# Value tiles cut in halves among the page values, an order of its own for each engine, and four ada slots behind the out slots, in a decoder layer on eight cores

## What was changed

- TensorE, ScalarE and VectorE each get a list of their own for the mixers. The value tiles move from MIDDLE into these lists; each is computed in two halves of four contraction steps (v, vb), with page values, turns and attention scores between.
- The turning of page probabilities (pvt) and the multiplication with the pages (val) are separate items. Pages of values have a semaphore for each half buffer; each half is refilled once its two pages are used. The sample's new values (group 8) take their turned probabilities in o_sb and come before groups 6 and 7.
- The splits of the second value slot and of the four out slots (high and low, 0 to 4) are placed singly; three out slots start on their SSD half ahead of the attention half.
- Ada slots 20 to 23 are loaded among the first up slots, multiplied after the out stage and once x_new is there, gathered in two banks, and summed and copied into modbc during the up stage.
- The SiLU gate of z is computed early, into other memory; the attention result is squared on ScalarE straight from its bank.

The diff at its core:

```diff
@@ -73,21 +73,34 @@
     ("dt", 0), ("x", 0), ("ada", 8), ("ada", 9), ("x", 1), ("own", "q"), ("mod", 4), ("dt_sum", 0), ("ada", 10), ("turn_q", 0), ("dt_sum", 1),
     ("x", 2), ("ada", 11), ("K", 0), ("dt_sum", 2), ("x", 3), ("mod", 5), ("turn_t", 0), ("ada", 12), ("K", 1), ("ada", 13), ("x", 4), ("mod", 6),
     ("ada", 14), ("K", 2), ("x", 5), ("ada", 15), ("conv", 5), ("K", 3), ("own", "C"), ("mod", 7), ("ada", 16), ("K", 4), ("ada", 17),
-    ("own", "z"), ("turn_c", 0), ("mod", 8), ("ada", 18), ("k", 0), ("ada", 19), ("K", 5), ("k", 1), ("mod", 9), ("ada", 20),
-    ("ada", 21), ("K", 6), ("k", 2), ("mod", 10), ("ada", 22), ("ada", 23), ("K", 7), ("k", 3), ("mod", 11), ("new", 0),
-    ("exp", 0), ("v", 0), ("att", 0), ("pv", 0), ("exp", 1), ("v", 1), ("turn_v", 0), ("exp", 2), ("att", 1), ("pv", 1), ("exp", 3), ("exp", 4),
-    ("v", 2), ("att_w", 0), ("att_t", 0), ("turn_v", 1), ("att", 2), ("pv", 2), ("v", 3), ("pv", 3), ("att_w", 1), ("att_t", 1), ("turn_v", 2),
+    ("own", "z"), ("turn_c", 0), ("mod", 8), ("ada", 18), ("k", 0), ("ada", 19), ("K", 5), ("z", 0), ("k", 1), ("mod", 9),
+    ("K", 6), ("k", 2), ("cfm", 0), ("K", 7), ("k", 3), ("near", 0), ("new", 0),
 ]
 
 MIXERS = [
-    ("tok", 0), ("tok", 1), ("att", 3), ("att_w", 2), ("pv", 4), ("tok", 2), ("tok", 3), ("turn_v", 3), ("tok", 4), ("att_w", 3), ("pv", 5), ("att_v", 0),
-    ("att_t", 2), ("z", 0), ("seg", 0), ("att_v", 1), ("att_t", 3), ("decay", 0), ("pv", 6), ("state", 0), ("turn_vs", 0), ("split", 0), ("split", 1),
-    ("low", 0), ("low", 1), ("gain", 0), ("att_v", 2), ("y", 0), ("pv", 7), ("att_v", 3), ("gate", 0), ("pv", 8), ("squares", 0), ("pv", 9), ("o", 0),
-    ("ssd", 0), ("mix", 1), ("split", 2), ("norm", 0), ("split", 3), ("out_s", 0), ("out_s", 1), ("mix", 0), ("low", 2), ("low", 3),
+    ("v", 0), ("pvt", 0), ("vb", 0), ("att", 0), ("val", 0), ("pvt", 1), ("v", 1), ("att", 1), ("turn_v", 0), ("vb", 1), ("val", 1), ("pvt", 2),
+    ("v", 2), ("att_t", 0), ("att", 2), ("turn_v", 1), ("vb", 2), ("val", 2), ("pvt", 3), ("v", 3), ("att_t", 1), ("att", 3), ("turn_v", 2), ("vb", 3),
+    ("val", 3), ("pvt", 4), ("tok", 0), ("tok", 1), ("turn_v", 3), ("tok", 2), ("tok", 3), ("tok", 4), ("val", 4), ("seg", 0), ("pvt", 5), ("state", 0),
+    ("att_v", 0), ("att_t", 2), ("val", 5), ("turn_vs", 0), ("y", 0), ("pvt", 6), ("att_v", 1), ("pvt", 8), ("att_t", 3), ("val", 8), ("att_v", 2), ("val", 6), ("pvt", 7),
+    ("att_v", 3), ("mix", 1), ("val", 7), ("o", 0), ("out_s", 0), ("out_s", 1), ("out_s", 2), ("mix", 0),
 ]
 
+ACT_MIXERS = [
+    ("high", 0), ("exp", 0), ("exp", 1), ("pvt", 0), ("v", 0), ("exp", 2), ("pvt", 1), ("att", 0), ("exp", 3), ("exp", 4), ("v", 1), ("att", 1), ("pvt", 2),
+    ("att_t", 0), ("high", 1), ("v", 2), ("pvt", 3), ("att", 2), ("att_t", 1), ("v", 3), ("pvt", 4), ("att", 3), ("tok", 0), ("tok", 1), ("tok", 2), ("tok", 3),
+    ("tok", 4), ("high", 2), ("decay", 0), ("pvt", 5), ("att_t", 2), ("pvt", 6), ("pvt", 8), ("att_t", 3), ("squares", 0), ("pvt", 7), ("mix", 1), ("high", 3),
+    ("norm", 0), ("high", 4), ("mix", 0),
+]
+
+DVE_MIXERS = [
+    ("low", 0), ("att", 0), ("dsel", 0), ("att", 1), ("turn_v", 0), ("att_w", 0), ("att_w", 1), ("turn_v", 1), ("att", 2), ("low", 1), ("turn_v", 2), ("att", 3), ("att_w", 2),
+    ("tok", 0), ("tok", 1), ("turn_v", 3), ("tok", 2), ("tok", 3), ("tok", 4), ("seg", 0), ("att_w", 3), ("decay", 0), ("state", 0), ("low", 2), ("turn_vs", 0),
+    ("gate", 0), ("gain", 0), ("ssd", 0), ("mix_low", 1), ("o", 0), ("low", 3), ("norm", 0), ("mix", 0), ("mix_low", 0), ("low", 4),
+]
+
 EARLY = (0, 1, 4, 5, 2, 3, 6, 7)
-TAIL = [("out", k) for k in range(4)] + [("up", k) for k in range(16)] + [("down", k) for k in range(16)]
+GATE2 = range(20, 24)
+TAIL = [("out", k) for k in range(4)] + [("ada", j) for j in GATE2] + [("up", k) for k in range(16)] + [("down", k) for k in range(16)]
...
+LOADED = TAIL[:4] + [("up", 0), ("ada", 20), ("up", 1), ("ada", 21), ("ada", 22), ("ada", 23)] + TAIL[10:]
+for item_ in [("ada", j) for j in EARLY] + MIDDLE + MIXERS + LOADED:
     FIRST[item_] = len(STREAM) if slots_of(item_) else len(STREAM) - 1
...
+for t_ in range(4):
+    FIRST["vb", t_] = FIRST["v", t_]
+DENSE = [i for i in MIDDLE + MIXERS + TAIL if i[0] in ("own", "x", "k", "v", "out", "up", "down")]
...
-                act.wait_ge(S("pages_used"), 2 * GROUPS)
+                act.wait_ge(S("values_used"), 2 * GROUPS - 2 * (HIGH[s] == 2))
...
+        def gate_part(n):
+
+            return (part, vmask)[n]
+
         def next_slots(item):
 
-            k = DENSE.index(item) + 1 if item else 0
-            if item == ("out", 2):
+            if item == ("out", 2) or item[0] == "ada":
                 return []
+            k = DENSE.index(item) + 1
             if item in (("out", 0), ("out", 1)):
                 k += AHEAD
             elif item and item[0] in ("out", "up", "down"):
                 k += AHEAD - 1
             elif item and item[0] == "v":
-
-                k += 1
-                if item[1]:
-                    return []
+                return []
             return [] if k >= len(DENSE) else [FIRST[DENSE[k]] + i for i in range(len(slots_of(DENSE[k])))]
 
...
-                    sp.wait_ge(S("o_ps"), 1)
+                    sp.wait_ge(S("values_used"), 2 * GROUPS)
...
-                if g >= 2:
+                if 2 <= g < GROUPS + 2:
                     pool.wait_ge(S("pages_used"), g - 1)
                 src = a["pages_k"] if g < GROUPS else a["pages_v"]
                 for q in range(IP):
                     page = g % GROUPS * IP + q
+                    if g >= GROUPS + 2 and q % 2 == 0:
+                        pool.wait_ge(S("values_used"), 2 * (g - 2 - GROUPS) + q // 2 + 1)
+                    loaded = S(f"pages_loaded{g % 2}") if g < GROUPS else S(f"values_loaded{g % 2}{q // 2}")
                     pool.indirect_dma_start(pages[:, g % 2, q * TP:(q + 1) * TP], None, src,
-                                            bass.IndirectOffsetOnAxis(idx[:, page:page + 1], 0))\
-                        .then_inc(S(f"pages_loaded{g % 2}"), 16)
+                                            bass.IndirectOffsetOnAxis(idx[:, page:page + 1], 0)).then_inc(loaded, 16)
...
+            def feat_tile(item, w, c0, m, fs=range(KT)):
+
+                n = PROJ.index(item)
+                b0, b1 = pair(item) if fs[0] == 0 else (bk[2 * (n % 2)], bk[2 * (n % 2) + 1])
+                for f in fs:
...
-                turned(pe, ("pv", g))
-                if g < GROUPS:
-                    pe.wait_ge(S(f"pages_loaded{g % 2}"), 16 * IP * (GROUPS // 2 + g // 2 + 1))
-                else:
+                turned(pe, ("pvt", g))
+                if g == GROUPS:
                     turned(pe, ("turn_vs", 0))
                 for q in range(IP if g < GROUPS else 1):
+                    if g < GROUPS and q % 2 == 0:
+                        pe.wait_ge(S(f"values_loaded{g % 2}{q // 2}"), 32 * (g // 2 + 1))
                     for h in range(H):
                         m = P if g < GROUPS else DT
                         v_ = pages[:, g % 2, q * TP + h * VD:q * TP + (h + 1) * VD] if g < GROUPS else vs[:, h * VD:(h + 1) * VD]
-                        ins = mm(bk[6][32 * h:32 * h + 32, 0:VD], pT[0:m, g % 2, q * P + 32 * h:q * P + 32 * h + 32], v_,
-                                 start=(g == 0 and q == 0), stop=(g == GROUPS))
-                ins.then_inc(S("pages_used") if g < GROUPS else S("o_ps"), 1)
+                        p_ = pT[:, g % 2, q * P + 32 * h:q * P + 32 * h + 32] if g < GROUPS else o_sb[0:DT, 32 * h:32 * h + 32]
+                        ins = mm(bk[6][32 * h:32 * h + 32, 0:VD], p_, v_, start=(g == 0 and q == 0), stop=(g == GROUPS - 1 and q == IP - 1))
+                    if g < GROUPS and q % 2 == 1:
+                        ins.then_inc(S("values_used"), 1)
+                if g == GROUPS:
+                    ins.then_inc(S("new_used"), 1)
...
-                elif kind in ("x", "k", "v"):
+                elif kind == "v":
+                    feat_tile(item, parts(pe, FIRST[item]), n % 2 * P, P, range(0, KT // 2))
+                elif kind in ("x", "k", "vb"):
                     s = FIRST[item]
-                    ins = feat_tile(item, parts(pe, s), n % 2 * P, P)
+                    if kind == "vb":
+                        ins = feat_tile(("v", n), parts(pe, s), n % 2 * P, P, range(KT // 2, KT))
+                    else:
+                        ins = feat_tile(item, parts(pe, s), n % 2 * P, P)
...
-                elif kind == "pv":
-
-                    if n <= GROUPS:
-                        pe.wait_ge(S("exp_done"), n // 2 + 1 if n < GROUPS else 5)
-                        b = turn_bank(item)
-                        if n < GROUPS:
-                            for q in range(IP):
-                                ins = tr(b[:, q * P:(q + 1) * P], sc[:, (IP * n + q) * P:(IP * n + q + 1) * P], ident)
-                        else:
```

(103 more changed lines are left out.)

27 lines of the change are left out of this document (12 added, 15 removed).

## The program it belongs to

```python
sh1, sc1, ga1, sh2, sc2, ga2 = split(silu(c) @ w_ada + b_ada, 6)
h = rmsnorm(x, g_mix) * (1 + sc1) + sh1
q, k, v, z, xbc, dt = split(h @ w_in)
o = attend(q, k, v)                 # 4 heads x 2 halves; the sample: 32 pages and 8 new rows
att = rmsnorm(o[0] - lam * o[1]) * subln_g * (1 - lam_init)
ssd = ssd_branch(silu(conv(xbc)), z, dt, state)     # gated, normalised
x = x + ga1 * (concat(att, ssd) @ w_out)
h2 = rmsnorm(x, g_ffn) * (1 + sc2) + sh2
x = x + ga2 * (relu(h2 @ w_up) ** 2 @ w_down)
y = rmsnorm(x, g_final)
# outputs: y, k, v, the last convolution rows and the final states
```

## Baseline

| | before |
|---|---|
| time, median of 3 runs | 386.31 us (385.2 to 386.93) |
| the profiled execution's own time | 386.43 us |
| its span, slowest core (core 7) | 384.9 us; the other cores 375.0 to 381.1 us |
| granted TensorE clock | 0.918 on core 7, 0.930 to 0.943 on the others |
| busy: TensorE / VectorE / ScalarE / GpSimd | 334.1 / 225.0 / 176.5 / 80.3 us |
| moved by DMA | 98.49 MB, mean 256 GB/s |

### One profiled run, no edit

How to read it: one execution, slowest core, us unless ns; L and a number is a source line. 1 busy time by engine, 2 the same in 40 slices (tenths; PEclk the granted TensorE clock), 3 DMA queues, 4 the chain that set the end, 5 groups by cost and what they waited for, 6 DMA issues and landing times.

```text
span 384.9 us, 7557 instructions; the slowest of 8 cores (375.0 to 384.9 us)
## 1 busy us (share of the span) xinstructions
PE 334.1 (87%) x2862; PEld 274.9 (71%) x2862; DVE 225.0 (58%) x340; ACT 176.5 (46%) x239; POOL 80.3 (21%) x86
## 2 busy tenths in 40 slices
PE   2865889999998979999999579948769999999992
PEld 0722568977764677768889457638659999999992
DVE  2136384878776443135321703666969888789862
ACT  1414254425358334135533315136075888696731
POOL 1000285004454505441035530200001000000000
PEclk9976579999999989999999955988959999999999
DMA  7999999996998998997245951650907999999900
GB/s 180 320 335 352 316 313 285 311 336 238 330 303 253 332 322 291 303 347 283 100 119 177 283 177 38 217 221 14 406 18 237 358 318 337 338 343 339 411 3 31
DMA packets 18582, 98.49 MB, mean 256 GB/s; under 512 B 3735, under 2 KB 3996, under 8 KB 9076
## 3 DMA queue, kind: packets, MB, share of 16 engines
q1 hardware_dynamic: 12708, 79.98, 61.9%
q0 software_dynamic: 5840, 18.04, 15.2%
HBM read 96.87 MB, written 1.14 MB: 255 GB/s over the span
## 4 chain that ended last, share of the span: by engine, by line
PE 61%; DVE 14%; DMA 11%; issue 6%; ACT 4%; SPq 1%; POOL 1%; DVEq 1%; ACTq 0%; POOLq 0%
PE bank L542 26%; PE bank L534 9%; DMA ring<-in_weights 9%; PE bank L535 8%; DVE ring_r L329 4%; PE bank L478 4%; DMA pages<-in_pages_v,idx 3%; ACT arena L826 2%; PE bank L563 2%; PE bank L652 2%; PE bank L512 1%; PE bank L741 1%; PE bank L695 1%; ACT high_r L320 1%; PE bank L704 1%
## 5 line engine op out<-in xcount | busy, mean ns | idle before, releaser
L534 PE MATMUL bank<-arena_r,high_r 128*128 128x260 f32 x224 | 60.7, 292 | 5.1 <-DVE ring_r L329 5.1
L542 PE MATMUL bank<-ring_r,arena_r 128*72 128x256 f32 (+1 forms) x216 | 62.1, 287 | 0.0
L446 POOL DMA_INDIRECT pages<-in_pages_k,idx x32 | 38.7, 1211 | 99.8 <-PE bank L652 57.7
L535 PE MATMUL bank<-arena_r,high_r 128*128 128x260 f32 x224 | 59.2, 286 | 0.0
L542 PE MATMUL bank<-high_r,arena_r 128*72 128x256 f32 (+1 forms) x304 | 56.5, 287 | 2.7 <-DVE arena_r L1136 2.6
L534 PEld LDWEIGHTS bank<-arena_r,high_r 128*128 128x128 f32 x224 | 43.0, 192 | 10.8 <-issue 10.8
L826 ACT ACTIVATE arena<-bank 128x260 f32<-128x260 f32 (+8 forms) x54 | 23.8, 474 | 56.1 <-PE bank L535 24.9
L329 DVE TENSOR_TENSOR ring_r<-ring,high_r 128x2048 fp32r<-128x2048 f32 x17 | 38.8, 2291 | 16.8 <-ACT high_r L320 16.8
L826 ACT ACTIVATE arena<-arena 128x523 f32<-128x523 f32 (+6 forms) x44 | 25.2, 585 | 43.6 <-DVE arena L1391 19.9
L446 POOL DMA_INDIRECT pages<-in_pages_v,idx x32 | 32.0, 1001 | 57.6 <-PE bank L563 41.4
L542 PEld LDWEIGHTS bank<-high_r,arena_r 128*72 128x72 f32 (+1 forms) x304 | 40.4, 147 | 4.1 <-issue 4.1
(11 more groups left out here) (258 smaller groups left out, 588.6 us busy)
## 6 DMA issues: line engine op xcount, KB each, us to landing
ring<-in_weights SPq DMA_DIRECT2D x56, 1024.0 KB, 11.5
arena<-in_weights SPq DMA_DIRECT2D x12, 1024.0 KB, 10.0
vtk<-in_weights SPq DMA_DIRECT2D x4, 1024.0 KB, 16.3
arena<-in_x_feat SPq DMA_DIRECT2D x2, 1040.0 KB, 9.0
arena<-in_gains SPq DMA_DIRECT2D x2, 288.0 KB
pages<-in_pages_k,idx POOLq DMA_INDIRECT x32, 9.7
pages<-in_pages_v,idx POOLq DMA_INDIRECT x32, 5.9
near<-bias_table POOLq DMA_DIRECT2D x2, 192.0 KB, 9.6
```

The source lines that it names most:

```text
L446: pool.indirect_dma_start(pages[:, g % 2, q * TP:(q + 1) * TP], None, src, bass.IndirectOffsetOnAxis(idx[:, page:page + 1], 0))\
L534: mm(b0[0:m, 0:HF], w_[:, f, c0:c0 + m], x[:, f, 0:HF], start=st, stop=en)
L535: ins = mm(b1[0:m, 0:HF], w_[:, f, c0:c0 + m], x[:, f, HF:T], start=st, stop=en)
L542: ins = mm(out, x_[:, f, m0:m0 + m], w_[:, j, :], start=start and j == 0 and k == 0, stop=stop and j == len(fs) - 1 and k == 2)
```

## On the chip

Faster: a run takes 3.1% less time than it did.

| | before | the change |
|---|---|---|
| time, median | 385.86 us (385.2 to 386.93, 4 runs) | 373.84 us (371.66 to 376.07, 4 runs) |
| ratio to before | | 0.9686, 95% interval 0.9623 to 0.9750 |
| span of the profiled execution | 384.9 us on core 7, the others 375.0 to 381.1 | 372.7 us on core 1, the others 360.2 to 372.5 |
| DMA | 98.49 MB, mean 256 GB/s | 98.49 MB, mean 264 GB/s |

What follows compares the result with a forecast made beforehand. The prediction took TensorE to bound the kernel where the change acts. Gains of 6 + 7.5 + 3 + 4 = 20.5 us, less 3 us and 3 us given back, left 14.5 us: 372 us, range 362 to 383 us.

Steps and rivals of the forecast that it cites:

- the tighter order: In the new engine orders, with exponentials right ahead of the first page values: 3 us given back.
- The page wait and its clock: Before 225 us, 6.1 us without matmuls should close; the clock should then not fall, worth 7.5 us more.
- The clock term: Behind the gap before 225 us: 15 us at a granted clock of 0.51 is about 7.5 us at full clock.
- The ada term: Main matmuls of four ada slots, 3.9 us without bias products, move into the 5.0 us wait ahead of the up stage.
- The output tiles: From 265 to 284 us: three of four output tiles no longer wait for splits, 3 us taken from idle time and clock.
- The transfers: Four more slots, 12.7 us of transfer, lie behind the out slots; up and down stages live on their lead: 3 us back.

## Looking back

### Why the prediction came out near, and where its steps missed

The prediction was 372 us, with TensorE named as the bound, 6 us for a closed wait for value pages, 7.5 us for the clock behind it, 3 us for earlier splits of the output weights and 4 us for the ada products in an idle place, less 3 us for the tighter order and 3 us for transfers. Measured were 373.84 us, ratio 0.9686. That the total is near is in part luck: terms that missed cancel.

Below, the mixers' stretch runs from the scores of the new tokens to the first matmul that combines the sample's attention, which stands behind the last page values; the output stretch runs from there to the first matmul of the up stage. The full change was also measured a second time, on another chip than the runs of its single parts, with a ratio of 0.9773.

**The main cause.** The mixers' new order makes the gain. With it alone, and ada slots 20 to 23 left among the key tiles, the ratio to before was 0.9746 (0.9653 to 0.9839); the ada part alone gave 0.9942 (0.9902 to 0.9982). On that same chip the full change with value pages refilled as a whole had 0.9755, and with up slots 0 and 1 split first 0.9761 (the two near-copies of the full change below), so nothing shows there that the ada part adds to the new order.

In that order the largest single piece that the runs isolate is that VectorE and ScalarE split the out slots early. Putting these splits back late into the full change lengthened the mixers' stretch to 77.0 us, against 71.0 and 69.1 us in the two near-copies (medians of the cores, same chip). In one core's trace 2.9 us of it are a wait for gated SSD rows behind the splits, and 2.4 us a wait for ScalarE, whose copies then stand ahead of the sample's probabilities; the kernel before had no such second wait. In the kernel before, the early splits of out slots 0 and 1 alone gave 0.65% (ratio 0.9935, 0.9892 to 0.9979): by the medians the way to the up stage became 3.4 us shorter, and TensorE's wait for VectorE at the sample's combination fell from 2.7 to 0.6 us on every core.

The second piece is the wait for value pages. Before, core 0 took 74.2 us for the mixers' stretch with TensorE idle for 8.3 us, of which 4.1 us were for pages and 2.7 us for VectorE's copy at the sample's combination. In the change it took 68.4 us with 4.1 us idle, none of it for pages and 0.6 us for the copy. No run took the page wait away alone, so its own share of the gain is open.

**What bounds the kernel: half right.** TensorE was called the bound. In the part that gains, the chain before ran through VectorE: 4.47 us of splits and 1.15 us of a gain row ahead of the gated SSD rows, then four more splits from 255.4 to 264.3 us. Such a chain can be read off before the change. The prediction named only two waits of TensorE, 4.9 us for pages and 5.0 us for the normalised rows. In TensorE's list VectorE's lateness stands as 2.7 us at the sample's combination and 0.9 us at the turn of the SSD rows, because TensorE did other work meanwhile. The Trainium skill, "VectorE: DVE Perf Modes", section on the TRN2 errata, gives (N+151)/0.96 ns for a float32 tensor_tensor, 2291 ns for 2048 elements. The trace agrees: by kind of split and core the means are 2278 to 2292 ns before and 2278 to 2294 ns after. So the splits were moved, not shortened.

**The page wait and its clock: the step that was mis-sized.** 13.5 us were expected from the closed wait and the clock behind it; from slowest core to slowest core the mixers' stretch gave 4.9 us, 80.2 to 75.3 us. TensorE's busy time in it fell from 71.30 to 69.05 us, so the clock gave at most 2.3 us where 7.5 us were expected; the other 2.6 us are less idle time. The clock term was read from one core. Before, the mean clock of this stretch was 0.89 on cores 4 and 7 but 0.95 to 1.00 on the other six, which took 71.9 to 74.2 us; the long spell of low clock was the trouble of two cores.

Nor is the page wait shown to bring that spell on. Before, core 6 waited 4.4 us for pages and took 74.0 us at a mean clock of 0.95, core 4 waited 4.8 us and took 79.9 us at 0.89. With value pages refilled as a whole, one core had no page wait at all and took 79.9 us at 0.87. And in the change the low clock isn't gone: on the slowest core 8.1 us run at 0.79, behind a stretch where TensorE was busy 7.16 of 10.8 us. That core and another had 75 us, the other six 67.6 to 69.5 us. The Trainium skill, "TensorE: Matmul & The Clock Gate", Part 1, gives the clock gate's two states as 1.2 and 2.4 GHz. The trace agrees: inside those 8.1 us the clock is 0.50 from 217 to 219 us and 1.00 from 221 to 224 us, so 0.79 is a time share of both.

What closed the page wait is not shown to one piece. Refilling the buffers in halves isn't it: with whole buffers the ratio was 0.9755, and no page wait came back. With whole value tiles and later page values the mixers' stretch had 73.7 us, against 71.0 and 69.1 us in the two near-copies of the full change, but TensorE waited there for copies that VectorE makes behind a softmax, and at most 0.3 us for pages.

**The ada term: right in kind, too small in size.** 4 us were counted, the main products only. With their bias products and the two gate products, 4 x (0.97 + 0.31) + 2 x 0.86 = 6.8 us leave the stretch of the key tiles. The part up to the new tokens' scores became 7.0 us shorter on the slowest core and 4.5 us by the medians. The wait of 5.0 us for the normalised rows took most of the products in: the output stretch is only 1.3 us longer with them than without (25.8 us, against 24.5 us with the ada slots put back). The up and down stages give much of it back, so the part alone is worth 0.6%.

**The output tiles: right, and a little more.** 3 us were taken. Without the ada products that stretch went from 29.1 to 24.5 us. TensorE's idle time in it fell from 9.9 to 6.4 us on a typical core, and the mean clock rose from 0.76 or 0.77 on all cores to 0.82 to 0.93. Which edit does it is open: splitting the out slots late left it at 26.3 us, splitting up slots 0 and 1 first left it at 25.8 us, each with 5 us of ada products inside; the two weren't undone together.

**The transfers: right in size, but not all of it is transfers.** 3 us were given back; the last stage grew from 100.8 to 103.8 us on the slowest core. The two gate products of the ada part, 1.7 us, now lie in it too, which leaves 1.3 us for the transfers. On the chip of the single parts the last stage was longer, 105.1 and 106.0 us in the two near-copies of the full change; with seven eighths of the four late loads taken away it took 102.8 us, so there the transfers cost 2.3 to 3.2 us.

**The tighter order: no cost seen.** The 3 us for the exponentials ahead of the first page values didn't show. On the slowest core TensorE waits 0.9 us at the new tokens' scores, for a copy by ScalarE, and the next 37.7 us are all busy.

The terms as measured are 4.9 us up to the sample's combination, 7.0 - 1.3 = 5.7 us for the ada part ahead of the last stage, and 4.6 us for the output tiles, less 3.0 us at the end: 12.2 us, against 14.5 us forecast. They are differences of the slowest cores, but for the 24.5 us behind the 1.3 and 4.6 us, a median from the chip of the single parts.

### What to carry to other kernels

Where an engine feeds another with split or copied weights, follow the chain of waits through the feeding engine as well. Work that could be done at any time and stands in front of a dependent chain can delay all of it, while TensorE's list of waits shows only what its filler work leaves over. Take a term that rests on the clock from all cores, not from the slowest alone, and look whether cores with the same wait have the same clock. Work moved into an idle place pays only what its loads don't take back later: look up what the transfers' pace leaves in the stage that they now precede. Measure a part against a control on the same chip.

### What the runs showed of the hardware

- The low clock lasted longer than the gap before it. On the slowest core before, TensorE lost 6.1 us in 16 and then ran 15 us at 0.51, busy throughout; in that time only 92 matmuls were recorded, the wide ones of the SSD state among them.
- Cores of one launch differ in how long the low clock lasts. Before, with 4.4 us of waits for pages one core ran the mixers at 0.95 on the mean, with 4.8 us another at 0.89, and 74.0 us became 79.9 us.
- The full change had a ratio of 0.9686 the first time and 0.9773 the second. The second time the up and down stages took 105.8 us in place of 103.2 us, by the medians. The intervals overlap, so this may be chance.
